# Memory keys and values of two layers computed inside an earlier expert stage, and cross attention by query tile

### What is the reference?

```python
def expert_choice_ffn(h, w_router, w_gate_e, w_up_e, w_down_e):
    ...   # 16 experts, 32 tokens each: silu(x @ gate) * (x @ up) @ down, added back to the tokens

def memory_cross_attention(hn, mem_n, w_xq, w_xkv, w_xo):
    q = to_heads(hn @ w_xq, XATTN_HEADS, XATTN_DIM)            # 4 heads of 128
    k, v = jnp.split(mem_n @ w_xkv, 2, axis=-1)
    k = to_heads(k, XATTN_HEADS, XATTN_DIM)
    v = to_heads(v, XATTN_HEADS, XATTN_DIM)
    sc = jnp.einsum('bhsd,bhmd->bhsm', q, k).astype(jnp.float32) * (XATTN_DIM ** -0.5)
    p = jax.nn.softmax(sc, axis=-1).astype(v.dtype)
    o = jnp.einsum('bhsm,bhmd->bhsd', p, v)
    return from_heads(o) @ w_xo

def second_block(x, mem, ...):
    h = x
    for l in range(DEPTH):
        hn = rms_norm_2(h, attn_norm_g[l])
        h = h + hybrid_mixer(hn, ...)
        h = h + memory_cross_attention(rms_norm_2(h, xattn_norm_g[l]), rms_norm_2(mem, mem_norm_g[l]),
                                       w_xq[l], w_xkv[l], w_xo[l])
    return rms_norm_2(h, final_norm_g)
```

### What was edited?

The four `w_xkv` slabs move in the plan from block two into the experts 8 to 11 of layer 1, between an expert's gate/up slabs and its down slabs; keys and values of both layers are computed there into buffers that last. The memory is transposed once, in expert 6, and multiplied by both gains. The experts of layer 1 get smaller buffers, and the memory's norm moves from expert 8 to expert 4. In block two, `K`, `W` and `m5` are gone; the list of TensorE is ordered anew around the first two units and around the moba units; the gates of the moba heads come later on VectorE; cross attention works on a query tile with all four heads at a time; and in layer 1 the norm of the first tile (`n3`) is made before the second tile is added up.

```diff
+MEMORY_AT = {8: (0, 0), 9: (0, 1), 10: (1, 0), 11: (1, 1)}
+MEMORY_TURNED = 6
...
-        plan += [("expert", l, s) for s in range(6 * E)]
+        for e in range(E):
+            plan += [("expert", l, 6 * e + s) for s in range(4)]
+            if l and e in MEMORY_AT:
+                plan.append(("xkv",) + MEMORY_AT[e])
+            plan += [("expert", l, 6 * e + s) for s in (4, 5)]
     for l in range(DEPTH):
         plan += [("in2", l, s) for s in (3, 4, 5, 6, 7, 0, 1, 2)]
-        plan += [("xkv", l, 0)]
         plan += [("out2", l, s) for s in range(2)]
-        plan += [("xq", l, 0), ("xkv", l, 1), ("xo", l, 0)]
+        plan += [("xq", l, 0), ("xo", l, 0)]
...
+            def turn_memory():
+                pe.wait_ge(*at("mem_normed", 1))
+                for n in range(4):
+                    t, half = n // 2, n % 2
+                    if n >= 2:
+                        pe.wait_ge(*at("mem_turned_read", n - 1))
+                    for k in range(4):
+                        mm = pe.transpose(ps[1 + 2 * half][:, k * P:(k + 1) * P],
+                                          MEM[:, t, (4 * half + k) * P:(4 * half + k + 1) * P], ident[:, :])
+                    mm.then_inc(sem("mem_turned"), 1)
+
+            def memory_side(layer, side):
+                i = where[("xkv", layer, side)]
+                w = slab_view(i)
+                slab_wait(pe, i)
+                pe.wait_ge(*at("mem_turned_read", 4))
+                for c in range(2 if side else 4):
+                    n = 6 * layer + 4 * side + c
+                    bank = (1, 3, 5)[n % 3]
+                    if n >= 3:
+                        pe.wait_ge(*at("mem_side_read", n - 2))
+                    for k in range(KC):
+                        if side:
+                            mm = pe.matmul(ps[bank][:, :], MEMT[layer][:, k, c * P:(c + 1) * P], w[:, k, :], ...)
+                        else:
+                            mm = pe.matmul(ps[bank][:, 0:SEQ], w[:, k, c * P:(c + 1) * P], MEMT[layer][:, k, :], ...)
+                    mm.then_inc(sem("mem_side"), 1)
+                last_release(pe)
...
+                if l and e == MEMORY_TURNED:
+                    turn_memory()
+                if l and e in MEMORY_AT:
+                    memory_side(*MEMORY_AT[e])
                 if e >= 4:
                     scatter(e // 4 - 1, range(e % 4 * ns, (e % 4 + 1) * ns))
...
-            for t in range(2):
-                turn_tile(f"m5@{l}", t, MEM)
+            columns("S0", "in2", 5, 0, HT2)
+            columns("S1", "in2", 5, 1, HT2)
             pe.wait_ge(*at(f"rope_diff@{l}", 2))
             turn_qk("QA", 1152, 1408)
             turn_qk("QB", 1280, 1536)
-            tile_ready(f"m5@{l}", 2 - 1)
             scores(0)
-            for j in range(3):
-                columns(f"S{j}", "in2", 5, j, HT2)
+            columns("S2", "in2", 5, 2, HT2)
+            columns("S3", "in2", 5, 3, HT2)
+            last_release(pe)
             turn(0)
             scores(1)
-            columns("S3", "in2", 5, 3, HT2)
-            last_release(pe)
             for j in range(2):
                 columns(f"S{4 + j}", "in2", 6, j, HT2)
             turn(1)
...
-            values(4)
             for t in range(2):
                 rows(f"V2{t}", "in2", 2, t, HT2, 0, P)
+            values(4)
+            pe.wait_ge(*at(f"rope_moba@{l}", 2))
+            turn_qk("QM0", 0, 384)
+            scores(5)
+            turn_qk("QM1", P, 384 + P)
+            turn_qk("QM2", 2 * P, 384 + 2 * P)
             columns("H0", "in2", 2, 1, HT2)
-            pe.wait_ge(*at(f"rope_moba@{l}", 2))
-            for u in range(3):
-                turn_qk(f"QM{u}", P * u, 384 + P * u)
-            scores(5)
+            turn(5)
+            scores(6)
             columns("H1", "in2", 2, 2, HT2)
+            values(5)
+            turn(6)
+            scores(7)
             columns("H2", "in2", 2, 3, HT2)
             last_release(pe)
-            turn(5)
-            scores(6)
-            columns("K0", "xkv", 0, 0, MEMT)
-            columns("K1", "xkv", 0, 1, MEMT)
-            turn(6)
-            scores(7)
-            values(5)
-            columns("K2", "xkv", 0, 2, MEMT)
-            columns("K3", "xkv", 0, 3, MEMT)
-            last_release(pe)
-            turn(7)
-            values(6)
             ...
+            values(6)
+            turn(7)
             values(7)
...
             turn_tile(f"n4@{l}", 0, XN4)
-            rows("W0", "xkv", 1, 0, MEMT)
+            tile_ready(f"n4@{l}", 0)
+            cross_queries(0)
             pe.wait_ge(*at(f"n4@{l}_xn", 2))
             turn_tile(f"n4@{l}", 1, XN4)
+            cross_scores(0)
             tile_ready(f"n4@{l}", 1)
-            columns("Q0", "xq", 0, 0, HT2)
-            columns("Q1", "xq", 0, 1, HT2)
-            cross_scores(0)
-            columns("Q2", "xq", 0, 2, HT2)
-            columns("Q3", "xq", 0, 3, HT2)
+            cross_queries(1)
             last_release(pe)
+            cross_turn(0)
             cross_scores(1)
-            cross_turn(0)
-            rows("W1", "xkv", 1, 1, MEMT)
-            last_release(pe)
-            cross_scores(2)
+            cross_values(0)
+            cross_out(0)
             cross_turn(1)
-            cross_values(0)
-            cross_scores(3)
-            ...   (the output product of tile 0, a head at a time between the heads' steps; then that of tile 1)
+            cross_values(1)
+            cross_out(1)
...   VectorE
             rope(0, 12, 64, 1, f"rope_moba@{l}")
-            gate(0, 4)
+            heads_out(4)
+            maxima(5)
             query_keys("QM1", 2, 0.125)
-            maxima(5)
-            gate(1, 5)
             scale_probs(5)
-            gate(2, 6)
+            gate(0, 4)
             maxima(6)
+            gate(1, 5)
...
             add_out("X10", 1, 0)
+            if l == 0:
+                normed("n3@1", 0, XN2)
```

More of the change, by code:

```diff
@@ L112 @@
     hid=2 * E, down=2 * E, oe=2 * E, scatter=2 * E, y_read=2 * E, x_add=2 * E,
-    unit_scores=12, unit_ready=12, unit_turned=12, unit_pt=12, unit_o=12, unit_read=12,
-    negmax=9, exps=9, sk_abs=3, sk_eabs=3, sk_log=3, sk_weights=3, lin_mm0=0, lin_mm1=0, lin_rd0=0, lin_rd1=0,
+    unit_scores=10, unit_ready=10, unit_turned=10, unit_pt=10, unit_o=10, unit_read=10,
+    negmax=7, exps=7, sk_abs=3, sk_eabs=3, sk_log=3, sk_weights=3, lin_mm0=0, lin_mm1=0, lin_rd0=0, lin_rd1=0,
     rope_diff=2, rope_moba=2, gate_exp=6, diff_gate=2, diff_merged=1, xo_mm=2, xo_rd=2,
 )
-GROUPS = ("G30 G40 G31 G41 QA QB S0 S1 S2 S3 S4 S5 V60 V61 V70 V71 H3 H4 H5 G00 G01 G10 G11 V20 V21 H0 "
-          "QM0 QM1 QM2 H1 H2 K0 K1 K2 K3 D0 D1 O00 O10 O01 O11 W0 Q0 Q1 Q2 Q3 W1 X00 X10").split()
+GROUPS = ("G30 G40 G31 G41 S0 S1 QA QB S2 S3 S4 S5 V60 V61 V70 V71 H3 H4 H5 G00 G01 G10 G11 V20 V21 "
+          "QM0 QM1 QM2 H0 H1 H2 D0 D1 O00 O10 O01 O11 Q0 Q1 X00 X10").split()
 BANK_OF = {name: (n % 2, n // 2 + 1) for n, name in enumerate(GROUPS)}
@@ L124 @@
 UNITS = [("diff", 0), ("diff", 1), ("stick", 0), ("stick", 1), ("stick", 2), ("moba", 0), ("moba", 1), ("moba", 2)]
-SOFT = {0: 0, 1: 1, 5: 2, 6: 3, 7: 4, 8: 5, 9: 6, 10: 7, 11: 8}
+SOFT = {0: 0, 1: 1, 5: 2, 6: 3, 7: 4, 8: 5, 9: 6}
 def signal(name):
@@ L211, in build @@
     XGT = reg_bc[:, 0:8192].rearrange("p (s k n) -> p s k n", s=2, k=KC)
[L212 to L216, removed]
+    GU, EG, RG, HE, OE = [], [], [], [], []
+    for ns, (gu, eg, rg, he) in ((2, (8192, 9216, 9728, 10240)), (1, (10240, 10752, 11008, None))):
+        GU.append(reg_bc[:, gu:gu + ns * COL].rearrange("p (s n) -> p s n", s=ns))
+        EG.append(reg_bc[:, eg:eg + ns * SEQ].rearrange("p (s c n) -> p s c n", s=ns, c=4))
+        RG.append(reg_bc[:, rg:rg + ns * SEQ].rearrange("p (s c n) -> p s c n", s=ns, c=4))
+        hidden = reg_e[:, 1024:1280] if he is None else reg_bc[:, he:he + ns * SEQ]
+        HE.append(hidden.rearrange("p (s c n) -> p s c n", s=ns, c=4))
+        OE.append(reg_a[:, 0:2048 * ns].rearrange("p (b s d) -> p b s d", b=2, s=ns))
     YT = reg_e[:, 4096:5120].rearrange("p (b n) -> p b n", b=2)
@@ L220, in build @@
     PB = reg_bc[:, 5120:8192].rearrange("p (b n) -> p b n", b=2)
-    XK = reg_bc[:, 8192:9216].rearrange("p (h n) -> p h n", h=4)
-    XV = reg_bc[:, 9216:10240].rearrange("p (t n) -> p t n", t=2)
+    XKV = [reg_bc[:, 8192:10240], reg_a[:, 2048:4096]]
+    XK = [kv[:, 0:1024].rearrange("p (h n) -> p h n", h=4) for kv in XKV]
+    XV = [kv[:, 1024:2048].rearrange("p (t n) -> p t n", t=2) for kv in XKV]
     XOT = reg_bc[:, 10240:11264].rearrange("p (k n) -> p k n", k=4)
@@ L226, in build @@
     XN4 = reg_bc[:, 0:2048].rearrange("p (t d) -> p t d", t=2)
-    FG = reg_bc[:, 4096:5120]
-    MSQ = reg_bc[:, 5120:7168].rearrange("p (t d) -> p t d", t=2)
+    FG = tmp[:, 1024:2048]
+    MSQ = reg_a[:, 2048:4096].rearrange("p (t d) -> p t d", t=2)
     QKT2 = reg_e[:, 0:4096].rearrange("p (i n) -> p i n", i=16)
@@ L233, in build @@
```

(185 more changed lines are left out.)

57 lines of the change are left out of this document (9 added, 48 removed).

### Where does the old version spend its time?

The page is one execution under the profiler, slowest core; times in us unless marked ns, Lnnn a source line. Parts: engine busy times, 40 slices in busy tenths (PEclk is TensorE's granted clock), DMA queues, the critical chain, the costliest instruction groups (busy, mean ns, idle before and its releaser), DMA issues.

```text
span 2522.3 us, 30630 instructions
## 1 busy us (share of the span) xinstructions
PE 2048.3 (81%) x13218; PEld 1051.6 (42%) x13218; DVE 670.9 (27%) x1606; ACT 412.5 (16%) x983; POOL 21.9 (1%) x42
## 2 busy tenths in 40 slices
PE   4998899898888888878989865656555799989998
PEld 3444554445433333334454421212111476547564
DVE  1030550035212222223351310111112263123522
ACT  1010620002210111001150210001000221122122
POOL 2000000000000000000000000000000000000000
PEclk8999999997999999998999888778887899999999
DMA  9116204721799999992303379999999222223230
GB/s 328 69 67 252 83 34 167 276 91 67 293 408 408 408 408 407 406 405 105 131 34 133 129 300 409 409 409 409 409 410 403 106 101 100 100 100 134 100 109 17
DMA packets 187044, 576.26 MB, mean 228 GB/s; under 512 B 7360, under 2 KB 7824, under 8 KB 186912
## 3 DMA queue, kind: packets, MB, share of 16 engines
q1 hardware_dynamic: 183936, 567.31, 58.3%
q0 software_dynamic: 2512, 6.84, 1.0%
q10 hardware_dynamic: 464, 0.16, 0.0%
HBM read 573.24 MB, written 1.05 MB: 228 GB/s over the span
## 4 chain that ended last, share of the span: by engine, by line
PE 40%; DMA 27%; issue 11%; PEld 9%; DVE 5%; PEldq 4%; ACT 3%; SPq 1%; DVEq 0%; ACTq 0%
DMA ring<-w_up_e 16%; PE ps L981 7%; DMA ring<-w_down_e 7%; PE ps L645 6%; PE ps L989 4%; PEld ps L645 4%; PEldq L655 4%; PE ps L778 3%; PE ps L923 3%; PEld ps L950 3%; PE ps L735 2%; PE ps L1098 2%; DMA ring<-w_ada 2%; DMA ring<-w_in 1%; PE ps L430 1%
## 5 line engine op out<-in xcount | busy, mean ns | idle before, releaser
L923 PE MATMUL ps<-ring,reg_bc 128*32 128x512 f32 x3072 | 412.1, 675 | 188.9 <-DMA ring<-w_up_e 180.8
L645 PE MATMUL ps<-ring,reg_a 128*128 128x512 f32 (+1 forms) x928 | 392.1, 583 | 12.9 <-DMA ring<-w_in 8.1
L923 PEld LDWEIGHTS ps<-ring,reg_bc 128*32 128x32 f32 x3072 | 94.8, 117 | 481.3 <-DMA ring<-w_up_e 282.0
L645 PEld LDWEIGHTS ps<-ring,reg_a 128*128 128x128 f32 x928 | 176.0, 191 | 225.9 <-issue 213.9
L950 PE MATMUL ps<-ring,reg_bc 128*32 128x256 f32 x3072 | 182.1, 385 | 72.1 <-issue 42.3
L981 PE MATMUL ps<-ring,reg_a 128*128 128x512 f32 (+2 forms) x512 | 175.6, 501 | 4.8 <-ACT reg_a L1439 2.5
L950 PEld LDWEIGHTS ps<-ring,reg_bc 128*32 128x32 f32 x3072 | 103.9, 110 | 135.0 <-issue 52.1
L1946 DVE TENSOR_TENSOR reg_e<-ps,reg_e 128x512 f32<-128x512 f32 x48 | 33.0, 687 | 449.4 <-PE ps L907 449.4
L989 PE MATMUL ps<-reg_a,ring 128*128 128x256 f32 x640 | 142.8, 381 | 4.8 <-ACT reg_a L1439 2.5
L1404 ACT ACTIVATE reg_bc<-ps 128x512 f32<-128x512 f32 x48 | 28.7, 597 | 649.8 <-PE ps L923 649.8
L1976 DVE COPY reg_a<-ps 32x256 f32<-32x256 f32 x192 | 80.7, 420 | 202.6 <-PE ps L950 200.2
(11 more groups left out here) (317 smaller groups left out, 1870.5 us busy)
## 6 DMA issues: line engine op xcount, KB each, us to landing
ring<-w_gate_e SPq DMA_DIRECT2D x128, 1024.0 KB, 13.5
ring<-w_up_e SPq DMA_DIRECT2D x128, 1024.0 KB, 16.3
ring<-w_down_e SPq DMA_DIRECT2D x64, 2048.0 KB, 16.7
ring<-w_in SPq DMA_DIRECT2D x34, 2048.0 KB, 9.3
ring<-w_ada SPq DMA_DIRECT2D x24, 2048.0 KB, 15.5
ring<-w_out SPq DMA_DIRECT2D x8, 2048.0 KB, 8.4
ring<-w_xkv SPq DMA_DIRECT2D x4, 2048.0 KB, 8.2
ring<-w_br_global SPq DMA_DIRECT2D x4, 1024.0 KB, 8.1
```

The source lines that it names most:

```text
L645: mm = pe.matmul(ps[b][:, c0:c1], lhs(t, k), w[:, k, c0:c1], start=(q == 0), stop=(q == len(chunks) - 1))
L923: mm = pe.matmul(ps[s][32 * j:32 * j + 32, :], XGT[:, s, 2 * q + k, e * CAP:(e + 1) * CAP], w[:, j // 2, k, (j % 2) * COL:(j % 2 + 1) * CO ...
```

### What were the times without the change?

| what | value |
|---|---|
| time, median of 3 (lowest to highest) | 2523.81 us (2522.45 to 2526.11) |
| the profiled execution: its time, its span | 2524.12 us, 2522.3 us |
| TensorE matmul busy | 2048.3 us (81%) |
| VectorE, ScalarE busy | 670.9 us (27%), 412.5 us (16%) |
| moved by DMA over the span | 576.26 MB, mean 228 GB/s |
| `w_xkv` slabs | 4 of 2048.0 KB, 8.2 us from issue to landing |
| chain that ended last, by engine | PE 40%, DMA 27%, issue 11%, PEld 9%, DVE 5% |

### What was predicted before the run?

DMA was taken to bound layer 1's experts, TensorE block two. 2524 - 49.5 (block two and norm) + 20.5 (slab transfers) + 4 (ring stalls) = 2499 us, expected between 2484 and 2515.

### Did it help?

The edit hardly moved the run time (-0.14%).

| what | before | after |
|---|---|---|
| time, median of 20 (lowest to highest) | 2524.7 us (2521.23 to 2530.32) | 2520.57 us (2517.82 to 2525.27) |
| ratio, 95% interval | | 0.9986 (0.998 to 0.9992) |
| span of the profiled execution | 2522.3 us | 2518.0 us |

What follows compares the result with a forecast made beforehand.

Steps and rivals of the forecast that it cites:

- the experts of layer 1 are bound by DMA at 409 GB/s: Experts of layer 1: DMA share 1.03 sets the pace, so four added slabs cost 5.1 us each, 20.5 us in all.
- TensorE's 0.62 of 31 us plus 14 us of memory work is 33 us of 36 and so just fits, with 4 us for stalls: Experts taking a seventh slab: TensorE's 33 us fits within 36 us of transfers; 4 us allowed for four-slab ring stalls.
- 55.5 us of keys and values leave the chain of block two and 14 us come back: Block two: removed key and value groups save 27.8 us a layer; lost cover and cross attention return 7 us a layer.
- The term for the norm: Between the two layers of block two: making the norm earlier saves some 2 us.
- the wait behind a gate's reciprocal goes too: Moba units of block two: this 1.76 us wait disappears; with the memory's transposes, an estimated 3 us a layer saved.
- the differential units lose cover: Block two: one column group less behind each differential unit; part of 7 us a layer given back, with cross attention.
- the memory products at a low clock hold up the ring: Layer 1 experts: some 12 us more in each of four, block two 10 us worse, about 2550 us; slower 0.07.

### Why was the prediction wrong?

The main cause: block two gave back about 41 us, not far from what was forecast, but the experts that took the work in grew by 38 us. 20.5 us of that are the bytes of four slabs at 409 GB/s, and some 18 us are pauses of the transfers, for which 4 us had been allowed. Of the 21.6 us between forecast and measurement the experts make some 13.5 and block two some 9.

- That the experts of layer 1 are bound by DMA at 409 GB/s: right. With neither slabs nor products the stage took 499.8 us (before: 501.8); with the slabs fetched and released at once it took 21.7 us more, forecast 20.5.
- That TensorE's 0.62 of 31 us plus 14 us of memory work is 33 us of 36 and so just fits, with 4 us for stalls: this step failed, and the mis-sized term is the stalls, 18 us in place of 4. It compared sums of time, as if a busy engine could run ahead of the other without limit. A transfer starts only into a released slot of the ring of four, and while TensorE works 16 us on one slab, three others (15.4 us) are all that can be fetched, and their transfers are already under way when it begins. In the trace the issuing queue stood still for 17.4 us, the rate fell from 409 to 360 GB/s, and TensorE then waited for the late weights. With the products alone, on resident data, the stage grew by 21.5 us and also had a pause in each of the four experts. With the same bytes and products in eight halves of some 7 us, in twice as many experts, the pauses were gone, the stage was 12.3 us shorter than after the change (527.5 to 539.8 us) and the kernel took 2511.0 us in place of 2520.6. The Trainium skill ("DMA: Bandwidth & Descriptors", Anatomy of one DMA — SWDGE (gpsimd) path) states that DMA engines do not wait on semaphores, that the issuing sequencer does so before it dispatches; the trace agrees for this ring, which SyncE issues: 16.9 of the 17.4 us are a wait of the issuing queue for TensorE.
- That 55.5 us of keys and values leave the chain of block two and 14 us come back: of the right size. The forecast for block two was 49.5 us with the norm between the layers; the trace showed 40.7, four other profiles with the same block two 35.7 to 40.1, and the kernel without any memory work in the experts was 41.5 us faster than before (2484.1 us). The term for the norm held: from the last product of the first layer to the first of the second it took 2.5 us after, 6.1 before.
- That the wait behind a gate's reciprocal goes too: this step failed, and its size is that of the shortfall of block two. With the key groups gone, less of TensorE's work stands between the moba units, and the gates of the next two heads stood ahead of the scaled probabilities on VectorE: TensorE was idle for 3.71 us before unit 6's transposes, and its waits behind a gate grew from 3.3 to 6.1 us a layer. With one gate moved behind the scaling, the stretch of the moba units (from the end of the last column group ahead of them to the first output row product) went from 40.4 and 43.4 us to 36.6 and 36.5, block two was 51.7 us shorter than before, and the kernel took 2507.2 us.
- That the differential units lose cover: seen, and small. TensorE now waits 1.35 us for the scaled probabilities of each of the two units, in both layers, where it did not wait before; the memory's transposes, 2.0 us a layer, are gone from the same stretch. From the first product of block two to the moba stretch layer 0 took 141.1 us (before 138.6), 2.1 us of it in slower first groups, and layer 1 133.5 us (before 134.8).
- That the memory products at a low clock hold up the ring, given as the way to slower: the hold-up came, and the low clock in part. Each of the four products ran its first 4 us at a granted clock of 0.50 to 0.58 and the rest at 1.00, and took 15.7 to 16.1 us where 14 were forecast; on resident data they took 14.0 to 14.4. The pauses came to four or five us an expert, not twelve. What the low clock added to the pauses was not tested by itself.

### What carries over to other kernels?

Before work is moved into the waits of a stage that is bound by transfers, compare the longest stretch in which it releases no slot with what the free slots can still take in, not the sums of busy time, and leave room: here 16 us against 15.4 us gave a pause of about 5 us. If the stretch is too long, cut the work into shorter pieces and spread them. Bytes that moved into this stage cost their full time at its rate (21.7 us for 20.5), so at best the product is had for nothing; in halves it still left 6.0 us. And when work leaves a chain, look at what it was covering: an order on another engine that cost little before (a gate ahead of a scaling) becomes the next wait.

### What did the runs show that was not expected?

TensorE slowed behind short idle spells in block two. After 3.71 us of waiting for unit 6 in layer 0, six transposes took 1.50 us at a granted clock of 0.53, where unit 5's had taken 0.82. In the stretch of the moba units of layer 1 (2391 to 2435 us), with the same wait of 3.7 us, the mean granted clock was 0.87, a mix of the levels 1.2 and 2.4 GHz; in layer 0 it was 0.96. With one gate moved behind the scaling that wait was gone in both layers: layer 0 got 3.8 us back, the length of the wait, and layer 1, at a clock of 0.95, 6.9 us. Four other profiles with the same block two and the same wait had 42.9 to 43.7 us and a clock of 0.86 to 0.88 in both layers, so the 40.4 us of layer 0 were the exception. Whether a wait costs more than its own length changed from place to place and from profile to profile.

The memory products were slower where they came behind a wait. The first came after 1.78 us of waiting, behind 20 us with a mean granted clock of 0.68; it ran at 0.50 for its first 4 us and took 16.06 us. The other three came after waits of 3.13, 3.48 and 1.77 us and took 15.70, 15.70 and 15.78. On resident data, with at most 0.3 us of waiting directly ahead of them, the four ran at 0.91 to 1.00 from the start and took 13.97 to 14.40 us.
